# Fillers that put every large on-chip buffer at a multiple of 64 bytes

## Chip, core and metric

The program runs on one core of a Trainium2 chip. The metric is device time in microseconds (us) for one execution; the median of several runs counts. The engines are TensorE (PE, with its weight loads shown as PEld), VectorE (DVE), ScalarE (ACT), GpSimd (POOL) and SyncE (SP), whose queue issues all transfers between device memory and the on-chip memory (SBUF).

## What is computed

Two blocks follow each other on one sequence of 256 tokens with 1024 features, all in float32. The first block has two attention layers, the second two layers that mix a convolution with a gated delta rule; the first of those ends in a dense feed-forward network, the second in a mixture of eight experts. Cut to its skeleton:

```python
def first_block(x, c, ...):
    for l in range(2):
        u = x * (1 + scale) + shift            # from c @ w_ada
        h = split_cols(u @ w_in)               # 19 projections
        mix = concat(dsa(h), forgetting_attention(h), nsa(h))
        y = (mix * silu(h["gate"])) @ w_out
        x = layer_norm(ALPHA * x + (1 + gate) * y)

def second_block(x, ...):
    for l in range(2):
        h = x @ w_in
        y_conv = silu(layer_norm(conv31(h_val * sigmoid(h_gate))))
        y_dn = chunk_gated_delta_rule(silu(conv4(q, k, v)), ...) * silu(z)
        x = layer_norm(ALPHA * x + concat(y_conv, y_dn) @ w_out)
        f = swiglu(x) if l == 0 else sum(combine[e] * swiglu_e(x) for e in range(8))
        x = layer_norm(ALPHA * x + f)
```

## The kernel before

Everything is written for the raw engines: each has one program, in `build`, and they meet at semaphores. The order on each engine is the order of the code, written out by hand; no scheduler or pool decides anything. The weights come through a ring of 5 slots of 16 KB per partition (`ring`, filled at L675), SP waiting for the last user of a slot before it issues the next load. Activations lie transposed in `uT`, 128 features by 256 tokens eight times; `x` holds the tokens in rows, and the rows of the layer norms come into `lng` and `lnb` (L660, L661).

The stages, in order of time: the adaptive shift and scale (to about 35 us), two attention layers (to about 530 us), the first mixer (to about 740 us), the dense network (to about 930 us), the second mixer (to about 1130 us), and the experts (to the end). In the mixers DVE runs a convolution of 31 taps (L2474: each tap multiplies `hpad` from element t on by a number from `cvec` and adds to `cacc`), one of 4 taps (L2489, `qkvpad` into `qkv`), and the doubling of a triangular inverse in `sq` (L2540 to L2563), for which POOL multiplies a mask into `lev` (L2059). POOL also makes the cosine half of the rotations (L2041, `raw_*` into `rope_t2`).

The dense network and the experts split every float32 weight into two parts that TensorE takes in its fast format fp32r. ACT copies the high part (L1619, `ff_hi`, `his`), DVE subtracts it from the weight (L2148, L2650), and three products are added (L1402 to L1404, L1433; L1489 to L1491 for gate and up, L1506 and L1523 for down). For the experts the unit is a piece of 1 MB: 14 raw slots, of which 10 are the ring's and 4 are `more_raw`, and 3 high slots in `his`. SP reloads a slot (L719) once TensorE has used its piece. An expert takes 42 pieces of 12 products each, and eight experts run one after the other.

Buffers are taken by the helper `sb`, which calls `nc.sbuf_tensor`: a stack per partition, each size rounded up to 32 bytes. Four groups, opened and closed one after the other, share the room behind the common buffers: `first` (attention), `second` (mixers), `third` (dense), `fourth` (experts).

```python
        def sb(name, shape, dtype=fp32):
            return place[0].enter_context(nc.sbuf_tensor(name, shape, dtype))
```

Of the kernel before, what the change touches and what calls it, by code (L numbers as in the profile page):

```python
# [8 lines left out]
P = 128  # L9
# [50 lines left out]
D_FE = 3584  # L60
KE = D_FE // P

RING = 5
SLOT = KD * 512
FE_PART = 512
# [275 lines left out]
def build(nc, A, out_dram):  # L341
    fp32, fp32r = mybir.dt.float32, mybir.dt.float32r
# [13 lines left out]

    loads, load_at, loaded, counts = [], {}, {}, [0] * RING

    def add_load(name, k, width, *src):

        n = len(loads)
        load_at[name] = n
        counts[n % RING] += 16 * len(src)
        loaded[name] = counts[n % RING]
        loads.append((name, k, width, src))
# [40 lines left out]
    ctx = ExitStack()  # L406
    with ctx:
        def sb(name, shape, dtype=fp32):
            return place[0].enter_context(nc.sbuf_tensor(name, shape, dtype))

        place = [ctx]
        semaphores = {}
# [6 lines left out]
        shared = ExitStack()  # L419
        place[0] = shared  # L420
        ring = sb("ring", [P, RING, SLOT])
        uT = sb("uT", [P, KD, T])
        shared.close()
        place[0] = ctx
        ring_r = sb("ring_r", [P, RING, SLOT], fp32r)
        uT_r = sb("uT_r", [P, KD, T], fp32r)
        const, const2 = sb("const", [P, NCONST]), sb("const2", [P, NCONST2])
# [4 lines left out]
        lnst = sb("lnst", [P, NT, 2, 6])  # L432
        lnmv = sb("lnmv", [P, NT, 4])
# [102 lines left out]
        place[0] = raws  # L536
        more_raw = sb("more_raw", [P, RAWS - 2 * RING, PIECE])
        raws.close()
# [2298 lines left out]
```

How the kernel before makes its waits and increments, by code:

```python
        def take(pe, job):  # L570
            if job.free_before:
                pe.wait_ge(bank_free[job.bank], job.free_before)
            return bank[job.bank]
# [1 line left out]
        def filled(eng, job):  # L576
            eng.wait_ge(bank_full[job.bank], job.fill)
            return bank[job.bank]
# [1 line left out]
        def weights(pe, name):  # L581
            n = load_at[name]
            pe.wait_ge(slot_loaded[n % RING], loaded[name])
            _, k, width, _ = loads[n]
            return ring[:, n % RING, 0:k * width].rearrange("p (k n) -> p k n", k=k)
# [37 lines left out]
        def copied(eng, job):  # L624
            eng.wait_ge(bank_free[job.bank], job.free_after)
# [5 lines left out]
            def link(ins):  # L632
                count[0] += 1
                ins.then_inc(sem, 1)
                eng.wait_ge(sem, count[0])
# [11 lines left out]
            def slot_free(sp, name):  # L647
                what = name[-1]
                if what.startswith("down") and what != f"down{NDOWN - 1}":
                    sp.wait_ge(S("down_used"), int(what[4:]) + 1)
                else:
                    j = jobs[(*name[:-1], LAST_USE[what])]
                    sp.wait_ge(bank_full[j.bank], j.fill)
# [1 line left out]
            def norm_rows(sp, q, g, b):  # L656
                if q:
                    sp.wait_ge(S("x_ready"), NT * q)
                sp.dma_start(lng[:, :], g.partition_broadcast(P)).then_inc(S("norm_rows"), 16)
                sp.dma_start(lnb[:, :], b.partition_broadcast(P)).then_inc(S("norm_rows"), 16)
# [107 lines left out]
            def done(ins, j):  # L769
                ins.then_inc(bank_full[j.bank], 1)
```

## Time and profile before

| | us |
|---|---|
| median of 3 runs | 2152.03 |
| lowest, highest | 2149.94, 2154.01 |
| the profiled execution: its time | 2157.44 |
| the profiled execution: its span, first to last instruction | 2154.8 |

| engine | busy us | share of the span |
|---|---|---|
| PE | 2088.3 | 97% |
| PEld | 1665.9 | 77% |
| DVE | 1510.5 | 70% |
| ACT | 1006.0 | 47% |
| POOL | 50.9 | 2% |

Busy time counts instructions, not how well they use the engine. The mean granted clock of TensorE is 0.974 of full speed. The chain that ended last is followed back from the last instruction to whatever released each step; its shares tell which engine a saved microsecond has to be saved on.

### The profile page before, as it was taken

The page shows a single profiled execution, that of the slowest core. Times are in us where ns is not written, and L with a number is a line of the kernel's source. Part 1 is how long each engine was busy: PE and PEld are TensorE (multiplying, and loading weights), DVE is VectorE, ACT ScalarE, POOL GpSimd, SP SyncE. Part 2 cuts the span into 40 slices and gives each one's busy share as a digit, 9 for nine tenths or more (in the row PEclk, how much of TensorE's full clock was granted, in tenths as well). Part 3 has the DMA queues.
Part 4 walks back from the last instruction along what each step waited for, and adds up shares of the span by engine and source line. Part 5 has one row for each costly group of instructions (what it writes and reads, how often), then busy time and mean ns, then how long its engine had stood idle before and what let it go on. Part 6 is the DMA issues. An engine that isn't in the chain of part 4 may idle for free.

```text
span 2154.8 us, 28044 instructions
## 1 busy us (share of the span) xinstructions
PE 2088.3 (97%) x10596; PEld 1665.9 (77%) x10596; DVE 1510.5 (70%) x1837; ACT 1006.0 (47%) x1082; POOL 50.9 (2%) x56
## 2 busy tenths in 40 slices
PE   7999999999998999999889999999999999999996
PEld 4786677756876799888747888888888888888885
DVE  4565434554597445438848888898888889888887
ACT  1121312122133334313236777777777777677674
POOL 0000000000011000000200000000000000000000
PEclk9998999999999999999988999999999999999999
DMA  9844043611621265452127999999999999999990
GB/s 356 279 140 159 30 146 99 226 43 38 217 79 40 92 202 196 172 183 81 44 107 291 395 355 368 347 355 372 330 374 337 367 346 355 376 327 375 333 368 20
DMA packets 238710, 502.18 MB, mean 233 GB/s; under 512 B 11275, under 2 KB 53027, under 8 KB 238627
## 3 DMA queue, kind: packets, MB, share of 16 engines
q1 hardware_dynamic: 238626, 501.03, 65.0%
q8 instruction: 57, 0.93, 0.2%
q14 instruction: 27, 0.21, 0.0%
HBM read 499.96 MB, written 1.05 MB: 233 GB/s over the span
## 4 chain that ended last, share of the span: by engine, by line
PE 89%; DVE 7%; ACT 2%; issue 1%; DMA 0%; SPq 0%; DVEq 0%; ACTq 0%
PE bank L1506 12%; PE bank L1489 9%; PE bank L1491 9%; PE bank L1490 9%; PE bank L757 6%; PE bank L1196 6%; PE bank L989 3%; PE bank L1064 3%; PE bank L765 3%; PE bank L1166 3%; PE bank L1433 3%; PE bank L1172 2%; PE bank L1404 2%; PE bank L1403 2%; PE bank L1402 2%; PE bank L1368 2%
## 5 line engine op out<-in xcount | busy, mean ns | idle before, releaser
L2650 DVE TENSOR_TENSOR ring_r<-ring,his 128x2048 fp32r<-128x2048 f32 x240 | 548.7, 2290 | 77.9 <-ACT his L1619 77.2
L1619 ACT ACTIVATE his<-ring 128x2048 fp32r<-128x2048 f32 x240 | 460.2, 1918 | 127.5 <-PE bank L1491 74.7
L1489 PE MATMUL bank<-his,xe_hi 128*128 128x512 f32 x896 | 354.1, 395 | 0.2 <-DVE ring_r L2650 0.2
L1491 PE MATMUL bank<-his,xe_lo 128*128 128x512 f32 x896 | 349.5, 390 | 0.0
L1490 PE MATMUL bank<-ring_r,xe_hi 128*128 128x512 f32 x704 | 274.2, 389 | 0.0
L2650 DVE TENSOR_TENSOR more_raw_r<-more_raw,his 128x2048 fp32r<-128x2048 f32 x96 | 219.7, 2290 | 27.5 <-ACT his L1619 27.4
L1619 ACT ACTIVATE his<-more_raw 128x2048 fp32r<-128x2048 f32 x96 | 184.2, 1919 | 54.6 <-PE bank L1506 29.1
L1489 PEld LDWEIGHTS bank<-his,xe_hi 128*128 128x128 f32 x896 | 168.2, 188 | 37.0 <-DVE ring_r L2650 3.3
L1491 PEld LDWEIGHTS bank<-his,xe_lo 128*128 128x128 f32 x896 | 168.2, 188 | 35.9
L1490 PEld LDWEIGHTS bank<-ring_r,xe_hi 128*128 128x128 f32 x704 | 132.3, 188 | 26.7
L1196 PE MATMUL bank<-uT,ring 128*128 128x256 f32 (+1 forms) x768 | 149.1, 356 | 0.0
L757 PE MATMUL bank<-uT,ring 128*128 128x256 f32 (+4 forms) x688 | 145.5, 368 | 0.0
L1196 PEld LDWEIGHTS bank<-uT,ring 128*128 128x128 f32 x768 | 130.6, 198 | 15.3 <-issue 0.5
L1506 PE MATMUL bank<-his,he_hi 128*128 128x512 f32 x440 | 136.3, 391 | 0.0
L1506 PE MATMUL bank<-his,he_lo 128*128 128x512 f32 x440 | 135.6, 389 | 0.0
L757 PEld LDWEIGHTS bank<-uT,ring 128*128 128x128 f32 (+3 forms) x688 | 114.4, 184 | 27.4 <-issue 6.5
L2474 DVE SCALAR_TENSOR_TENSOR cacc<-hpad,cvec,cacc 128x256 f32<-128x256 f32 x240 | 109.7, 529 | 0.1
L2148 DVE TENSOR_TENSOR ring_r<-ring,ff_hi 128x2048 fp32r<-128x2048 f32 (+1 forms) x34 | 74.2, 2226 | 49.4 <-ACT ff_hi L1619 49.4
L1402 PE MATMUL bank<-uT_r,ff_hi 128*128 128x256 f32 (+1 forms) x384 | 108.6, 283 | 0.0
L1404 PE MATMUL bank<-uT_r,ring_r 128*128 128x256 f32 (+1 forms) x384 | 108.2, 282 | 0.0
L1403 PE MATMUL bank<-u_lo,ff_hi 128*128 128x256 f32 (+1 forms) x384 | 108.2, 282 | 0.0
L1619 ACT ACTIVATE ff_hi<-ring 128x2048 fp32r<-128x2048 f32 (+1 forms) x34 | 61.4, 1858 | 85.2 <-PE bank L1404 57.0
(439 smaller groups left out, 3093.4 us busy)
## 6 DMA issues: line engine op xcount, KB each, us to landing
ring<-in_moe_w_gate_dram SPq DMA_DIRECT2D x96, 1024.0 KB, 5.2
ring<-in_moe_w_up_dram SPq DMA_DIRECT2D x80, 1024.0 KB, 5.3
ring<-in_moe_w_down_dram SPq DMA_DIRECT2D x64, 1024.0 KB, 4.9
more_raw<-in_moe_w_down_dram SPq DMA_DIRECT2D x48, 1024.0 KB, 5.0
ring<-in_w_in_dram SPq DMA_DIRECT2D x16, 2048.0 KB, 11.4
more_raw<-in_moe_w_up_dram SPq DMA_DIRECT2D x32, 1024.0 KB, 5.2
ring<-in_w_ada_dram SPq DMA_DIRECT2D x12, 2048.0 KB, 10.8
ring<-in_w_out_dram SPq DMA_DIRECT2D x8, 2048.0 KB, 9.6
```

What stands on the lines that cost most here:

```text
L757: last = mm(b[0:n, to + tokens.start:to + tokens.stop], w[:, k, a:a + n], uT[:, k, tokens], start=(k == 0), stop=(k == KD - 1))
L1196: last = mm(b[:, f * T + tokens.start:f * T + tokens.stop], w[:, k, a:a + P], uT[:, k, tokens], start=(k == 0), stop=(k == KD - 1))
L1402: mm(o, hi[:, k, a], u_hi[:, k, tokens], start=(k == 0), stop=False)
L1403: mm(o, hi[:, k, a], u_lo[:, k, tokens], start=False, stop=False)
L1404: last = mm(o, lo[:, k, a], u_hi[:, k, tokens], start=False, stop=(k == KD - 1))
L1489: mm(bank[b][:, :], xe_hi[:, k, :], hi[:, kk, :], start=(k == 0), stop=False)
L1490: mm(bank[b][:, :], xe_hi[:, k, :], lo[:, kk, :], start=False, stop=False)
L1491: last = mm(bank[b][:, :], xe_lo[:, k, :], hi[:, kk, :], start=False, stop=(k == KD - 1))
L1506: last = mm(bank[6 + c][:, :], a[:, k, :], w[:, kk, 512 * c:512 * c + 512], start=(q == 0 and k == 0 and a is he_hi and w is hi), stop=(q ...
L1619: return go(out, in_, ACT.Copy, scale=scale)
L2474: ins = stt(cacc[:, f, :], src, w, cacc[:, f, :], ALU.mult, ALU.add)
L2650: tt(piece_lo(s), piece_raw(s), piece_hi(s).bitcast(fp32), ALU.subtract).then_inc(S("lo_ready"), 1)
```

## The change

`sb` puts a filler of 32 bytes behind every buffer whose size, counted modulo 64, is between 1 and 32 bytes; since the allocator rounds to 32, such a buffer would end at an odd multiple of 32. Two small buffers, `lnst` (96 bytes) and `lnmv` (32 bytes), are left out of the rule and make 128 bytes together.

```diff
+LINE = 64
...
         def sb(name, shape, dtype=fp32):
-            return place[0].enter_context(nc.sbuf_tensor(name, shape, dtype))
+            made = place[0].enter_context(nc.sbuf_tensor(name, shape, dtype))
+            if name not in ("lnst", "lnmv") and 0 < math.prod(shape[1:]) * 4 % LINE <= LINE // 2:
+                place[0].enter_context(nc.sbuf_tensor(f"{name}_fill", [P, LINE // 8], fp32))
+            return made
```

16 fillers result. No instruction is added, removed, moved or changed in shape on any engine or queue; only start addresses differ. Where buffers start within a partition, in bytes modulo 256 (modulo 64 in brackets), in the built programs:

| buffers | before | now |
|---|---|---|
| ring, ring_r, uT, uT_r, const | 128 (0) | 128 (0) |
| const2, x, rows, vecs, lng, lnb | 96 (32) | 128 (0) |
| first: gate1p | 160 (32) | 0 (0) |
| first: raw_*, rot_*, rope_t2, ksS, kwS | 224 (32) | 64 (0) |
| first: dv, fq, fk, fv, vsw, ff, ident_r, causal_r, ff_r | 32 (32) | 128 (0) |
| first: sg, mix, isc, select_r | 192 (0) | 128 (0) |
| first: p_sb, pT, cmp_s | 0 (0) | 192 (0) |
| second: wba, cvrow, cvec | 128 (0) | 192 (0) |
| second: hpad | 160 (32) | 0 (0) |
| second: cacc, sig, qkvpad | 128 (0) | 0 (0) |
| second: qkv, sq, sz, ktok, kT, vb, kdec, decay, attnT, lev, S1 | 32 (32) | 192 (0) |
| third: ff_hi, u_lo, h_hi, h_lo, hs | 128 (0) | 192 (0) |
| fourth: more_raw, more_raw_r, his, xe_*, he_*, ye_*, total, pick | 128 (0) | 192 (0) |
| fourth: pickT | 160 (32) | 0 (0) |

Some views of a buffer start inside it: the normalized convolution `cn` lies in `sig`, the inverse's two tables X and XT in `sq`, its Y in `lev`, and Lw, LT and o in `qkvpad`.

## Rows read from the trace of the kernel before

**Rows 1.** The page: share of the span and TensorE's clock, then the chain.
```profile
PE 2088.3 (97%) x10596; PEld 1665.9 (77%) x10596; DVE 1510.5 (70%) x1837; ACT 1006.0 (47%) x1082; POOL 50.9 (2%) x56
...
PE 89%; DVE 7%; ACT 2%; issue 1%; DMA 0%; SPq 0%; DVEq 0%; ACTq 0%
```
**Rows 2.** Windows: us; busy us of PE, PEld, DVE, ACT, POOL; clock, DMA share, GB/s.
```profile
560.00:740.00 180.00, 167.66 (x922) 131.89 (x921) 141.30 (x283) 56.82 (x108) 16.60 (x12) 0.93 0.27 87
...
1320.00:1440.00 120.00, 119.93 (x560) 99.50 (x559) 105.20 (x67) 86.82 (x61) 0.00 (x0) 1.00 0.97 354
```
**Rows 3.** The chain in order of time (start us, us, what): two expert rounds.
```profile
1254.06 1.93 ACT his L1619
...
1344.72 5.44 PE bank L1506 x24
...
1378.37 1.93 ACT his L1619
```
**Rows 4.** Line L2474, convolution taps 1 to 13 of the second mixer (ns: min/median/max).
```profile
L2474 DVE SCALAR_TENSOR_TENSOR cacc<-hpad,cvec,cacc x52: 474/480/485, 973.8 to 1008.6; 128x256 f32<-128x256 f32 x52
```
**Rows 5.** Groups by line and shape, DVE: busy us, mean ns of one.
```profile
L2631 DVE TENSOR_TENSOR hs<-bank,hs 128x512 f32<-128x512 f32 x11 | 7.6, 692 | 56.0 <-PE bank L1404 56.0
...
L2563 DVE TENSOR_TENSOR sq<-sq,bank 128x512 f32<-128x512 f32 x44 | 29.0, 684 | 11.7 <-PE bank L1172 11.7
```
**Rows 6.** Groups by line and shape, ACT, 512 elements from PSUM.
```profile
L1619 ACT ACTIVATE lev<-bank 128x512 f32<-128x512 f32 x24 | 14.3, 597 | 65.9 <-PE bank L1172 65.7
L1619 ACT ACTIVATE uT<-bank 128x512 f32<-128x512 f32 x21 | 11.9, 596 | 47.1 <-PE bank L830 24.6 <-PE bank L1177 18.1 <-PE bank L1154 4.3
...
L1619 ACT ACTIVATE sg<-bank 128x512 f32<-128x512 f32 x8 | 4.7, 592 | 0.0
```
**Rows 7.** Groups by line and shape, PE, products of 128 columns.
```profile
L1196 PE MATMUL bank<-uT,ring 128*128 128x128 f32 x256 | 29.2, 275 | 0.0
...
L1172 PE MATMUL bank<-kT,qkv 128*128 128x128 f32 x32 | 3.9, 275 | 0.0
```
**Rows 8.** Groups by line and shape, PE, dense network.
```profile
L1402 PE MATMUL bank<-uT_r,ff_hi 128*128 128x256 f32 x320 | 90.7, 283 | 0.0
...
L1433 PE MATMUL bank<-ff_hi,h_hi 128*128 128x512 f32 x88 | 27.2, 390 | 0.0
...
L1402 PE MATMUL bank<-uT_r,ff_hi 128*128 128x128 f32 x64 | 18.0, 281 | 0.0
```

**Rows 9.** DMA issues of the page: KB each, median us from issue to landing.
```profile
ring<-in_moe_w_gate_dram SPq DMA_DIRECT2D x96, 1024.0 KB, 5.2
ring<-in_moe_w_up_dram SPq DMA_DIRECT2D x80, 1024.0 KB, 5.3
...
more_raw<-in_moe_w_up_dram SPq DMA_DIRECT2D x32, 1024.0 KB, 5.2
```
**Rows 10.** DMA view of 1200 to 1320 us: GB/s in slices of 3 us.
```profile
GB/s 388 386 404 408 386 386 386 399 409 404 408 389 386 388 387 386 386 386 403 403 389 339 109 384 388 400 350 380 391 385 144 395 306 371 397 388 229 382 378 395
```
**Rows 11.** The chain in the first mixer, 618 to 640 us.
```profile
618.50 0.61 DVE sq L2540
...
619.13 0.70 DVE sq L2541
...
619.85 1.68 DVE sq L2540
...
621.55 1.65 DVE sq L2541
...
627.86 1.91 DVE qkv L2489 x2
...
629.79 1.89 DVE qkv L2489 x2
...
631.71 0.88 DVE qkv L2489 x2
...
634.98 3.69 DVE cacc L2474 x5
...
639.31 0.87 DVE cacc L2474 x2
```
**Rows 12.** Line L2059, POOL in the mixers (ns: min/median/max).
```profile
L2059 POOL TENSOR_TENSOR lev<-qkvpad,const x24: 1262/1448/1756, 619.7 to 1062.8; 128x512 f32<-128x512 f32 x24
```
**Rows 13.** Groups by line and shape, POOL: mean ns of one.
```profile
L2041 POOL TENSOR_TENSOR rope_t<-raw_iq,const 128x512 f32<-128x512 f32 x2 | 2.5, 1266 | 132.0 <-ACT raw_iq L1619 132.0
```

## The prediction

> **What bounds the kernel.** I read the page first. TensorE is busy for 97% of the span, and 89% of the chain that ended last is TensorE's, 7% DVE's, nothing that counts is a transfer's [rows 1]. Then the windows, to see where this is not one number: in the experts TensorE is busy for 119.93 of 120 us at full clock, with the transfers in flight 97% of the time at 354 GB/s; in the first mixer it is busy for 167.66 of 180 us and DVE for 141.30, so there DVE is waited for [rows 2]. Then the chain in order of time: the experts repeat every 1378.37 - 1254.06 = 124.31 us, of which 24 fast products take 5.44 us, 227 ns each from start to start [rows 3]. An expert has 42 pieces, so a piece takes 124.31 / 42 = 2.96 us, and its 12 products alone 12 x 0.227 = 2.72. Eight experts are 995 us, nearly half of the whole.
>
> So there are two places where an address could cost or give time: the products of the experts and of the dense network, through TensorE, and the mixers, through DVE.
>
> **The change, part by part.** It moves addresses and nothing else: no instruction, wait or transfer is new, and each queue keeps its order. The sum is therefore (number of accesses to moved buffers) x (what the new address changes in one). The 16 fillers themselves cost no time, since nothing writes them.
>
> *What stays.* `ring`, `uT` and `const`, from which all projections read, don't move at all. The buffers of the dense network and of the experts move by 64 bytes, but stood at a multiple of 64 already. What the change is about, an odd multiple of 32 turned into a multiple of 64, happens in `x`, `lng`, `lnb`, `const2`, in about half of the attention's buffers and in most of the mixers'.
>
> *DVE.* The convolution is the best probe that the trace has: tap t reads `hpad` from 4t bytes further on, and its four rows lie 1144 bytes apart, while `cacc` stays put. Taps 1 to 13 thus read from 52 addresses at many distances from a multiple of 64, and all 52 took 474 to 485 ns, median 480 [rows 4]. Nothing steps by more than 11 ns, and a start at a multiple of 64 gets no better than the rest. Of 512 elements, one operand from PSUM and the other read and written in place, `sq` (an odd multiple of 32) took 684 ns and `hs` (a multiple of 64) 692 [rows 5]. Cost taken: 0. Bound: 8 ns of 692, 1%, either way. DVE has 7% of the chain, 151 us, so at most 1.5 us.
>
> *ACT.* 512 elements out of PSUM took 597 ns into `lev` (odd), 596 into `uT` and 592 into `sg` (both multiples of 64) [rows 6]. Cost taken: 0; at most 5 ns of 597, on 2% of the chain: 0.4 us.
>
> *TensorE before the experts.* The 128-column products took 275 ns both from `uT` and `ring` (multiples of 64) and from `kT` and `qkv` (both odd) [rows 7]. Cost taken: 0. Here the odd multiple of 32 is shown to cost nothing.
>
> *TensorE in the dense network and the experts.* Here the row to compare with is missing: all of `ring_r`, `his`, `more_raw_r`, `xe`, `he` stood 128 bytes past a multiple of 256, and all but `ring_r` now stand 192 past. The nearest rows are those of the paragraph above, where operands at 32 and at 128 past a multiple of 256 are equally fast. I take 0 and keep 1 ns per product as the bound in both directions: 8 x 42 x 12 = 4032 products are 4.0 us, and the dense network's 3 x (320 + 64 + 88) = 1416 products [rows 8] 1.4 us more: 5.4 us.
>
> *POOL.* The mixers' multiplication took 1262 ns at the least [rows 12] with its input in `qkvpad` (a multiple of 64), that of the rotations 1266 with input and output both odd [rows 13]. So the input's place is worth 4 ns. Where the medians are higher than this, at 1448, DVE and POOL hold each other up; the order that leads to that is not touched. Cost taken: 0. The case in which all three operands are multiples of 64 has no row; it is the faster rival below.
>
> *Transfers.* 96 of the 336 pieces land in `more_raw`, at 5.2 us from issue to landing where pieces of the same size into `ring` have 5.2 and 5.3 [rows 9]. The ring doesn't move, `more_raw` goes from 128 to 192 past a multiple of 256. When the queue is full it moves 386 to 388 GB/s for long stretches [rows 10], 1.0486 MB / 387 = 2.71 us a piece, against the 2.96 that TensorE needs. So an expert leaves 42 x (2.96 - 2.71) = 10.5 us spare, and whatever the transfers lose is hidden up to there: 10.5 us over 12 pieces, 0.87 us or 32% on each piece into `more_raw`. That TensorE is busy for all but 0.07 of 120 us [rows 2] says that the cover holds now. If it went, TensorE would be late next. Cost taken: 0.
>
> [...]
>
> **The sum:** 0 in every term. The profiled execution took 2157.44 us, of which 2154.8 are its span; it lies 5.4 us, 0.25%, above the median of the three runs, so I forecast the next profiled one near 2155 and the median, which is asked for, at 2152.0. A measurement of this kernel can tell about 0.2%, 4.3 us, from no change.
>
> **Rivals.**
> - *TensorE's fast reads mind the new place (slower).* The place is L1489 to L1506 and L1402 to L1433, where one operand of most products now starts 192 past. It decides at once, since TensorE has no slack there: 0.8 ns per product is 4.3 us. Were each 5% longer, 11 ns on 227, the 4032 products would cost 46 us and the dense network, most of whose products are half as long, some 10: 2208. For it: no row shows a fast product at another place. Against it: the start-to-start time is the same 227 ns whatever slot and operand, and the slow format shows no such thing [rows 3, 7]. Chance 0.04.
> - *The transfers bind (slower).* From +32% per piece into `more_raw`; at +50%, 12 x 1.36 - 10.5 = 5.8 us per expert, 46 over eight: 2198. [...] Chance 0.01.
> - *POOL's multiplication gets shorter (faster).* In the mixers POOL holds DVE up on the chain: L2540 takes 1.68 us in place of 0.61, L2541 1.65 in place of 0.70, a pair of L2489 1.89 in place of 0.88 [rows 11]. That is 1.07 + 0.95 + 1.01; the pair before it adds 1.03, and five taps at 3.69 us in place of 5 x 0.435 add 1.51: 5.6 us. If the holding went altogether in both mixers, 11.1 us would go: 2140.9. It decides from the 4.3 us on, when the 1262 ns fall by more than a third, and no row hints at that [rows 12, 13]. Chance 0.04.
> - *The change doesn't do what it says.* The start addresses are listed above, and all but `lnmv` and the fillers are multiples of 64. But for the half of the time that the experts take, and for the projections, they were before; there it does nothing, which is no change again. It is part of the forecast.
>
> **How the numbers follow.** No change 0.91, slower rivals 0.05, faster rival 0.04. An unlucky median moves 0.01 to either side: faster 0.05, same 0.89, slower 0.06. The range takes in the three runs (2149.9 to 2154.0), and on top the bound of 1 ns per product (2152.0 + 5.4 = 2157.4) and below it the least with which the faster rival would count (2152.0 - 4.3 = 2147.7): 2147.7 to 2157.4.
>
> **What the changed profile would show.** Right: L2474, taps 1 to 13, still at a median of 480 ns; L1506 x24 at 5.44 us; the experts' period 124.3 us; pieces into `more_raw` at about 5.2 us; L2059 no lower than 1262; TensorE's clock and the mixers' windows as before. Wrong: a period of 125 us or more, with the products longer (first rival) or with TensorE waiting for transfers (second); L2059's least well under 1200 and fewer L2540, L2541, L2489 beyond 1.4 us (third). Were the mixers' windows shorter with the same instruction times, then something in how DVE and POOL take turns moved that I hold for untouched.

## The result, and the profile after

| | before | after |
|---|---|---|
| median, us (8 runs each, taken together) | 2154.43 | 2159.53 |
| lowest to highest | 2149.94 to 2157.21 | 2157.24 to 2162.36 |
| ratio after / before, 95% interval | | 1.0024 [1.0014, 1.0035] |
| the profiled execution: time, span | 2157.44, 2154.8 | 2159.22, 2157.1 |
| mean granted TensorE clock | 0.974 | 0.976 |

The change costs 5.1 us; the interval reaches from 3.0 to 7.5 us. Lines behind L409 have numbers higher by 4 in the changed kernel: L1506 is L1510 there, L1489 to L1491 are L1493 to L1495, L1402 to L1404 are L1406 to L1408, L1433 is L1437.

First the page of the changed kernel: busy time, the chain's shares, and three rows of its DMA issues.

```profile
PE 2091.8 (97%) x10596; PEld 1659.6 (77%) x10596; DVE 1511.0 (70%) x1837; ACT 1007.1 (47%) x1082; POOL 51.0 (2%) x56
...
PE 92%; DVE 6%; ACT 1%; issue 1%; DMA 0%; SPq 0%; DVEq 0%; ACTq 0%
...
ring<-in_moe_w_gate_dram SPq DMA_DIRECT2D x96, 1024.0 KB, 5.2
ring<-in_moe_w_up_dram SPq DMA_DIRECT2D x80, 1024.0 KB, 5.2
...
more_raw<-in_moe_w_up_dram SPq DMA_DIRECT2D x32, 1024.0 KB, 5.2
```

TensorE is busy for 3.5 us more with as many instructions; DVE, ACT and POOL stand within 1.1 us of [rows 1], and the transfers land after the same 5.2 us [rows 9]. Next the windows, columns as in [rows 2].

```profile
560.00:740.00 180.00, 167.53 (x923) 131.86 (x922) 140.52 (x280) 56.81 (x108) 16.84 (x12) 0.93 0.25 82
...
1320.00:1440.00 120.00, 119.98 (x555) 98.75 (x554) 104.02 (x62) 86.07 (x60) 0.00 (x0) 1.00 0.96 350
```

The mixer is as it was. In the experts TensorE is still busy for all of the 120 us, at full clock, but gets through 555 products where it got through 560, and the transfers follow with 350 GB/s in place of 354. So TensorE doesn't wait: its products have become longer. The chain of the changed kernel in order of time (start us, us, what) says which.

```profile
1323.81 5.55 PE bank L1510 x24
...
1340.82 5.44 PE bank L1510 x24
...
1357.73 5.55 PE bank L1510 x24
...
1374.76 5.49 PE bank L1510 x24
...
1466.09 5.44 PE bank L1510 x24
```

The 24 products of L1510 now come in two kinds: 5.44 us, as in [rows 3], and 5.55 us; the row of 5.49 begins with a piece of the long kind and ends with one of the short. From one of the short ones to the same one of the next expert the chain takes 1466.09 - 1340.82 = 125.27 us, where [rows 3] had 124.31. The timeline shows what sets the two kinds apart (start us, us, operation; "x2" is the product for either half of the columns). One full round of six products, in the kernel before with the low part in `more_raw_r`, and in the changed one with it in `ring_r`:

```profile
1345.01 0.61 PE L1506 MATMUL bank<-more_raw_r,he_hi 128*128 128x512 f32 x2
1345.47 0.62 PE L1506 MATMUL bank<-his,he_lo 128*128 128x512 f32 x2
1345.92 0.62 PE L1506 MATMUL bank<-his,he_hi 128*128 128x512 f32 x2
1346.37 0.39 PE L1506 MATMUL bank<-more_raw_r,he_hi 128*128 128x512 f32 x1
```
```profile
1358.03 0.62 PE L1510 MATMUL bank<-ring_r,he_hi 128*128 128x512 f32 x2
1358.49 0.62 PE L1510 MATMUL bank<-his,he_lo 128*128 128x512 f32 x2
1358.95 0.62 PE L1510 MATMUL bank<-his,he_hi 128*128 128x512 f32 x2
1359.42 0.62 PE L1510 MATMUL bank<-ring_r,he_hi 128*128 128x512 f32 x2
```

A round takes 1346.37 - 1345.01 = 1.36 us, and with `ring_r` 1359.42 - 1358.03 = 1.39. Read so from the start times of all products, and taken as medians, with the later runs beside them ("three" and "six" are a round of gate or up, and of down, in ns; the period in us; the last column from the start of the experts' first product to that of their last, in us):

| kernel | three, ring | three, more_raw | six, ring | six, more_raw | dense three | dense six | period of an expert | all experts |
|---|---|---|---|---|---|---|---|---|
| before | 680 | 680 | 1360 | 1360 | 360 | 1360 | 124.30 | 991.6 |
| after | 687 | 680 | 1387 | 1360 | 353 | 1387 | 125.28 | 999.4 |
| 64 bytes ahead of third and fourth | 687 | 680 | 1387 | 1360 | 353 | 1387 | 125.25 | 999.2 |
| fillers in first and second alone | 680 | 680 | 1360 | 1360 | 360 | 1360 | 124.34 | 991.9 |
| all buffers by 64 | 680 | 680 | 1360 | 1360 | 360 | 1360 | 124.30 | 991.5 |
| 32 bytes ahead of third and fourth | 695 | 680 | 1380 | 1360 | 353 | 1380 | 125.59 | 1001.9 |
| 256 bytes ahead of fourth | 680 | 680 | 1360 | 1360 | 360 | 1360 | 124.30 | 991.6 |
| `more_raw` alone by 64 | 680 | 697 | 1360 | 1380 | 360 | 1360 | 124.80 | 995.6 |
| `u_lo` alone by 128 | 680 | 680 | 1360 | 1360 | 353 | 1360 | 124.33 | 991.8 |
| the change, all distances back at 0 | 680 | 680 | 1360 | 1360 | 360 | 1360 | 124.30 | 991.7 |

The two upper rows hold the whole result. An expert has 704 / 8 = 88 threes from the ring and 8 down pieces of 2 sixes in it: 88 x 7 + 16 x 27 = 1048 ns, against 980 ns by which its period grew; eight experts make 7.8 us. The dense network's 44 sixes cost 44 x 27 = 1.2 us, and its 320 threes, 6.6 ns shorter on average, give back 2.1 us; from its first product to its last it took 198.0 us in place of 199.1, 1.1 less. That is 7.8 - 1.1 = 6.7 us, inside the interval of 3.0 to 7.5.

The two profiled spans differ by 2.3 us only. The rest went in two stages in which the granted clock of the two executions differs. Here are 120 to 330 us, in the attention layers, of the kernel before and of the changed one:

```profile
120.00:330.00 210.00, 207.44 (x1034) 142.77 (x1033) 95.35 (x244) 40.85 (x134) 7.41 (x8) 0.95 0.33 113
```
```profile
120.00:330.00 210.00, 207.40 (x1046) 141.33 (x1045) 95.28 (x244) 41.03 (x134) 7.41 (x8) 0.97 0.33 113
```

The mean granted clock was 0.95 here before and 0.97 after (a mean over stretches at full and at half clock: in the kernel before it was 0.50 from 172 to 178 us and 1.00 from 180 to 188 us), and by the start times of the same instructions the changed kernel leaves the stage 2.7 us ahead. From the dense network's end to the experts it gains another 1.6 us; the clock from 1130 to 1200 us was 0.89 before and 0.94 after. 6.7 - 2.7 - 1.6 is 2.4, which is the 2.3 but for rounding. The kernel with 64 bytes ahead of `third` and `fourth`, whose attention and mixers stand where they stood, gains the same 1.6 us in its profile, so this gain is no effect of the fillers.

### The profile page after: what moved, and what is told of

Its sections match the earlier page's. It is cut to its first block, busy times and chain, and to the rows that moved or that the text cites. A ratio compares the mean times of both kernels' runs of the same rounds, so it can differ in the third digit from the quotient of the medians.

```text
span 2157.1 us, 28044 instructions
## 1 busy us (share of the span) xinstructions
PE 2091.8 (97%) x10596; PEld 1659.6 (77%) x10596; DVE 1511.0 (70%) x1837; ACT 1007.1 (47%) x1082; POOL 51.0 (2%) x56
## 4 chain that ended last, share of the span: by engine, by line
PE 92%; DVE 6%; ACT 1%; issue 1%; DMA 0%; SPq 0%; DVEq 0%; ACTq 0%
PE bank L1510 14%; PE bank L1493 10%; PE bank L1494 9%; PE bank L1495 9%; PE bank L761 6%; PE bank L1200 6%; PE bank L1068 3%; PE bank L993 3%; PE bank L769 3%; PE bank L1170 3%; PE bank L1437 3%; PE bank L1176 2%; PE bank L1407 2%; PE bank L1406 2%; PE bank L1408 2%; PE bank L1372 2%
## 5 line engine op out<-in xcount | busy, mean ns | idle before, releaser
L1493 PE MATMUL bank<-his,xe_hi 128*128 128x512 f32 x896 | 355.2, 396 | 0.1
L1495 PE MATMUL bank<-his,xe_lo 128*128 128x512 f32 x896 | 349.8, 390 | 0.0
L1493 PEld LDWEIGHTS bank<-his,xe_hi 128*128 128x128 f32 x896 | 168.3, 188 | 38.3 <-DVE ring_r L2654 2.6
L1495 PEld LDWEIGHTS bank<-his,xe_lo 128*128 128x128 f32 x896 | 168.2, 188 | 37.8
L1510 PE MATMUL bank<-his,he_hi 128*128 128x512 f32 x440 | 137.3, 393 | 0.0
L1510 PE MATMUL bank<-his,he_lo 128*128 128x512 f32 x440 | 136.6, 392 | 0.0
L1406 PE MATMUL bank<-uT_r,ff_hi 128*128 128x256 f32 (+1 forms) x384 | 108.0, 281 | 0.0
L1408 PE MATMUL bank<-uT_r,ring_r 128*128 128x256 f32 (+1 forms) x384 | 106.3, 277 | 0.0
```

Source lines behind the costliest of these rows:

```text
L1406: mm(o, hi[:, k, a], u_hi[:, k, tokens], start=(k == 0), stop=False)
L1408: last = mm(o, lo[:, k, a], u_hi[:, k, tokens], start=False, stop=(k == KD - 1))
L1493: mm(bank[b][:, :], xe_hi[:, k, :], hi[:, kk, :], start=(k == 0), stop=False)
L1495: last = mm(bank[b][:, :], xe_lo[:, k, :], hi[:, kk, :], start=False, stop=(k == KD - 1))
L1510: last = mm(bank[6 + c][:, :], a[:, k, :], w[:, kk, 512 * c:512 * c + 512], start=(q == 0 and k == 0 and a is he_hi and w is hi), stop=(q ...
```

## The experiments

The theory after these readings: what counts is not where a buffer begins but how far, modulo 256 bytes, the buffers lie apart that TensorE reads in fast products one after another. `ring_r`, `uT_r`, `his`, `more_raw_r`, `xe_*`, `he_*` and the dense network's own buffers all stood at 128 past a multiple of 256, at distance 0; the change moved all of them but `ring_r` and `uT_r` by 64. Its rivals: the place itself counts (192 is worse than 128); the cost lies in the attention and the mixers, whose odd buffers moved; the clock.

**Which groups.** The first kernel moves the groups `third` and `fourth` by 64 bytes and nothing else.

```diff
         third = ExitStack()
         place[0] = third
+        sb("room3", [P, 16])
...
         fourth = ExitStack()
         place[0] = fourth
+        sb("room4", [P, 16])
```

> Before, with 64 free bytes in front of the groups third and fourth and no other filler: dense network and experts stand 64 bytes further from the ring, attention and mixers as before. Distance theory (TensorE's fast products get longer when buffers read one after the other lie 64 bytes apart within 256): everything the change did to the experts comes back, a period of 125.2 us per expert in place of 124.3, six down products with a ring piece 1.387 us in place of 1.360, three gate/up products 0.687 in place of 0.680, three gate/up products of the dense network 0.353 in place of 0.359; total 4 to 7 us over before. Rival (the aligned buffers of attention and mixers, or their loads, cost the time): period 124.3 and total as before.

Measured: 2159.93 us against 2154.45, ratio 1.0028 [1.0016, 1.0039]. The chain has the two kinds of L1506 (L1508 here) again:

```profile
1342.55 5.44 PE bank L1508 x24
...
1359.46 5.55 PE bank L1508 x24
...
1376.49 5.49 PE bank L1508 x24
```

All six kinds of round are those of the changed kernel, and the total is 5.5 us over before. (The dense three of the kernel before, 0.359 us in the expectations, is 0.360.) So these 64 bytes are the whole of it. The second kernel puts fillers into `first` and `second` (attention and mixers) alone, by a list `filled_up` that is filled ahead of `first` and emptied ahead of `third`; the common buffers, `third` and `fourth` stay where they were.

```diff
-            return place[0].enter_context(nc.sbuf_tensor(name, shape, dtype))
+            made = place[0].enter_context(nc.sbuf_tensor(name, shape, dtype))
+            if filled_up and 0 < math.prod(shape[1:]) * 4 % 64 <= 32:
+                place[0].enter_context(nc.sbuf_tensor(f"{name}_fill", [P, 8], fp32))
+            return made
...
+        filled_up.append(1)
         place[0] = first
...
+        filled_up.clear()
```

> Before, with the fillers only inside the groups first and second, where the buffers of attention and mixers now start at multiples of 64; dense network and experts exactly as before. Distance theory: period 124.3 us, total within 2 us of before. Rival (aligned buffers of attention and mixers cost the time): 4 to 7 us over before.

Measured: 2156.55 us, ratio 1.0015 [1.0006, 1.0024], with every kind of round as before and a period of 124.34 us. The time in the experts and the dense network is gone, but 0.15% stay, just beyond the 2 us that were expected, for which I found no instruction. What comes of it stands at the end of this section.

**Place or distance.** The third kernel moves everything by 64 bytes, the ring too: the same new places for `his`, `xe` and `he` as in the changed kernel, at the old distances.

```diff
+        sb("room", [P, 16])
         ring = sb("ring", [P, RING * SLOT])
```

> Before, with 64 free bytes in front of the ring: every buffer moves by 64 bytes, so all distances stay and every buffer of the experts, the ring too, stands 192 past a multiple of 256. Distance theory: period 124.3 us, dense gate/up 0.359, total within 2 us of before. Rival (a start 192 past a multiple of 256 is itself dear): all pieces at 1.387 and 0.687, those of more_raw too, so 10 to 14 us over before.

Measured: 2154.71 us, ratio 1.0003 [0.9993, 1.0012]; all rounds and the period as before. The place itself counts for nothing (at most 0.12%, by the interval), which the distance theory wants. The fourth kernel takes the disputed cost by itself: TensorE alone, on zeros, in the order of L1489 to L1491 and of L1506, with one of the operands moved by 0 to 256 bytes. It computes nothing of the reference.

```python
def cycle(kind, k, by, n):
    if kind == "up":
        for w, m in (("hi", "hi"), ("hi", "raw"), ("lo", "hi")):
            mm(bank[0][:, 0:n], still_at(w, k, by["w"]), data(m, k, 0, by, n), start=True, stop=True)
    ...
```

> TensorE alone, computing none of the reference (zeros are stored): the experts' pattern of products on zeros, 36 products per setting, a short product from a tile named gap between two settings. Three buffers: high part (moving), raw part (moving), activations (stationary); one at a time is moved by 0, 4, 8, 16, 32, 48, 64, 96, 128, 160, 192, 224, 256 bytes. In order: gate/up pattern with 512 columns moving raw, stationary, high; down pattern the same three; then gate/up with 256 columns moving raw, stationary, stationary and high, high. Distance theory: 36 products take 36 x 0.227 = 8.16 us with all at distance 0; moving raw by 64 costs about 2% in the down pattern and 1% in gate/up, with 256 columns some distance makes it faster by about 1.7%; the same numbers without any other engine at work. Rival (other engines' accesses to SBUF collide with TensorE's and the distance between buffers sets how): all settings take the same time here. Open, to be read: which pair of buffers counts, and whether it repeats every 64, 128 or 256 bytes.

Its timeline, with the low part ("raw") moved by 4, 32, 128, 192 and 256 bytes; each row holds twelve threes, and the next sweep begins behind the last (moved by 0 again):

```profile
40.54 8.60 PE L52 MATMUL bank<-moving,still 128*128 128x512 f32 x36
...
65.97 8.63 PE L52 MATMUL bank<-moving,still 128*128 128x512 f32 x36
...
99.92 8.56 PE L52 MATMUL bank<-moving,still 128*128 128x512 f32 x36
...
116.78 8.52 PE L52 MATMUL bank<-moving,still 128*128 128x512 f32 x36
...
133.59 8.43 PE L52 MATMUL bank<-moving,still 128*128 128x512 f32 x36
...
141.89 8.43 PE L52 MATMUL bank<-moving,still 128*128 128x512 f32 x36
```

At 256 the row is as short as at 0. From the start times, a three, and a six of the down kind, take:

| low part moved by | 0 | 4 | 16 | 32 | 64 | 96 | 128 | 160 | 192 | 224 | 256 |
|---|---|---|---|---|---|---|---|---|---|---|---|
| three, ns | 680 | 696 | 697 | 700 | 697 | 693 | 694 | 693 | 687 | 694 | 680 |
| six, ns | 1360 | 1393 | 1387 | 1387 | 1380 | 1393 | 1387 | 1400 | 1387 | 1380 | 1360 |

In the changed kernel the high part went up by 64 and the ring's low part stayed, so the low part lies 192 on, modulo 256: 687 and 1387 ns, which is what the kernel has. TensorE alone shows it, so it is neither a transfer nor another engine at its side. With the stationary operands moved instead, 16 bytes cost nothing (680 and 1360), but 4 bytes 696 and 1395, and 64 bytes 700 and 1400.

The same run tries a three with 256 columns, where distance 0 is among the slow settings: 360 ns with all at 0, and 340 to 365 in the others. The shortest has both stationary operands moved by 64 bytes. Here are the rows of twelve threes with the stationary operands at 0 and at 64; read from the ninth product on, a three takes 360.0 and 340.0 ns:

```profile
747.58 4.55 PE L52 MATMUL bank<-moving,still 128*128 128x256 f32 x36
...
773.82 4.34 PE L52 MATMUL bank<-moving,still 128*128 128x256 f32 x36
```

**Forecasts by the table.** With 32 in place of 64 bytes the low part lies 224 on; with 256 bytes it lies at 0 again.

```diff
-        sb("room3", [P, 16])
+        sb("room3", [P, 8])
...
-        sb("room4", [P, 16])
+        sb("room4", [P, 8])
```

> Before, with 32 free bytes in front of the groups third and fourth in place of 64. The run of products alone had, with the raw part moved against the rest by 224 bytes of 256 (the same distance), 0.6935 us for three gate/up products in place of 0.680 and 1.380 for six down products in place of 1.360; moved by 192 (the change) it had 0.687 and 1.387, which are the very numbers of the changed kernel. Distance theory: ring pieces at 0.6935 and 1.380, pieces of more_raw at 0.680 and 1.360; an expert has 88 gate/up threes and 16 down sixes from the ring, so 88 x 13.5 + 16 x 20 ns = 1.5 us longer per expert, 12 us over eight, a total 9 to 13 us over before (the dense network may give back up to 2). Rival (what counts is whether a start is a multiple of 64 or not, with a price of its own): some other cycle, the same for ring and more_raw.

Measured: 2162.46 us against 2154.13, ratio 1.0051 [1.0032, 1.0069]. The short and the long kind of L1506:

```profile
1341.68 5.44 PE bank L1508 x24
...
1358.71 5.57 PE bank L1508 x24
...
1467.27 5.44 PE bank L1508 x24
```

The six is 1380, as forecast, the three 695 for a forecast of 693.5, and the period 1467.27 - 1341.68 = 125.59 us. Half the distance costs more than the whole, 1.3 us per expert in place of 1.0. The medians lie 8.3 us apart, somewhat under the 9 to 13 that were forecast. The trace has the same sum: the experts take 10.3 us more, and the dense network gives back 1.9.

> Before, with 256 free bytes in front of the group fourth. Distance theory: distances count modulo 256, so every cycle as before (0.680 and 1.360), period 124.3 us, total within 2 us. Rival (any distance counts, or where in SBUF the buffers lie): period above 124.7 us.

Measured, with `sb("room4", [P, 64])` at the head of `fourth` as its only edit: 2154.04 us, ratio 1.0003 [0.9992, 1.0013], rounds and period as before. The move is four times that of the change, and costs the experts nothing (the dense network's buffers stayed where they were).

**All distances.** Two kernels with TensorE alone, which compute nothing of the reference, try 512 settings each: three operands in steps of 32 bytes, the fourth fixed. The first takes the dense network's order with 256 columns, and at its end ordinary float32 products; the second the experts' gate and up with 512.

> TensorE alone on zeros, computing none of the reference. First the dense network's gate/up pattern, 256 columns: stationary high, high, ring; moving high, low, high. The ring stays at 0, the other three buffers stand at all of 0, 32 to 224 bytes: 512 settings of 27 products. Then ordinary float32 products of 512, 256 and 128 columns, the stationary or the moving buffer moved by 0, 4, 16, 32, 64, 96, 128, 192 bytes. Distance theory: three products take 0.360 us with all at 0, the slowest or nearly; the best settings 0.340 or less, as the run before showed with both stationary buffers moved by 64; the settings of the changed kernel (high stationary 64, moving high 0, moving low 64) 0.353. The float32 products show no step over 1% at any distance, which would be why attention, mixers and projections didn't change. Rival: float32 products move by 2% and more as well.

> The same for the experts' gate/up pattern with 512 columns: the ring part stays at 0, the high part, the high and the low activations at all of 0, 32 to 224 bytes: 512 settings of 18 products. Distance theory: all at 0 gives 0.680 us for three, the least of all or within 1% of it; most others 0.687 to 0.713. If some setting lies clearly under 0.680, a layout of the experts that beats the kernel before follows from it: 1% is 8 us.

With 512 columns a three takes 680.0 ns with all at distance 0, and in no other of the 512 settings: the next best has 685.3, the median one 696.3, the worst 710.3. (All are read from the ninth product on.) So the experts' gate and up before stood at the best of these places, and any move of one operand alone by 32 to 224 bytes had to cost. With 256 columns it is the other way round: all at 0 takes 360.0 ns, and only 7 of the 512 settings take longer; the median one takes 353.5, the change's 355.0, the best (weight high by 128, both parts of the activations by 64) 344.7. The 0.340 or less of the forecast wasn't reached: with the four operands as far apart as in the 340.0 of the run before (here both parts of the activations by 192), the sweep has 353.3, and with the low activations alone by 64 the two runs have 360.0 and 353.3. With 256 columns the distances alone thus don't settle the time. That most settings are shorter than distance 0 is where the changed kernel got its 2.1 us back. And ordinary float32 products, nine of 512 columns in a row, which the trace has as 18 products: the row of 7.97 us below came 15 times in 16, with either operand moved by 0 to 192 bytes against the other, the sixteenth with 7.98. In fp32r moving the stationary operands by 64 bytes cost 3% (700 ns for 680); here it costs nothing (7.97 us both times). How far the moving operands of successive ordinary products lie apart wasn't varied.

```profile
1726.00 7.97 PE L62 MATMUL bank<-moving_f,still_f 128*128 128x512 f32 x18
...
1796.53 7.98 PE L62 MATMUL bank<-moving_f,still_f 128*128 128x512 f32 x18
```

**The mirror.** If the distance counts, moving `more_raw` alone has to spoil its own pieces and leave the ring's alone.

```diff
         place[0] = fourth
+        sb("room4", [P, 16])
...
+        sb("room5", [P, 48])
```

(The first stands ahead of `more_raw`, the second behind it, so that what follows is 256 bytes on.)

> Before, with more_raw and more_raw_r alone moved by 64 bytes (64 free bytes in front, 192 behind); every other buffer of the experts stays at distance 0 from the ring. This is the mirror of the change, in which the ring's pieces became slow and those of more_raw did not. By the run of products alone (raw part moved by 64): more_raw pieces 0.697 us for three gate/up products and 1.380 for six down products, ring pieces 0.680 and 1.360. Distance theory: per expert 24 x 17 + 12 x 20 ns = 0.65 us, 5 us over eight; total 3 to 6 us over before. Rival (buffers 192 past a multiple of 256, or the transfers into more_raw, are the cost): as in the change, ring pieces slow.

Measured: 2157.80 us against 2155.77, ratio 1.0009 [1.0000, 1.0018]. The chain, with an expert's period from the first row to the last, 124.81 us:

```profile
1344.34 5.53 PE bank L1508 x24
...
1361.23 5.44 PE bank L1508 x24
...
1378.04 5.52 PE bank L1508 x24
...
1469.15 5.53 PE bank L1508 x24
```

Short and long have changed places: pieces from `more_raw` take 697 and 1380 ns, those of the ring 680 and 1360. The sizes are the table's at 64. By 24 threes and 12 sixes an expert should have grown by 0.65 us and grew by 0.50; in the trace all eight take 4.0 us more. The medians show 2.0, less than the 3 to 6 that were forecast, and the interval's upper end is 3.9. The end of this section says why the medians show less.

**Two versions by the theory.** One leaves the experts at distance 0 and moves only `u_lo`, the low part of the dense network's activations, by 128 bytes (`rows` moves into `first` to make room). The other is the changed kernel with 192 bytes ahead of `third` and of `fourth`: every buffer at a multiple of 64, and all distances at 0.

```diff
         place[0] = third
+        sb("room3", [P, 32])
         u_lo = sb("u_lo", [P, KD, T], fp32r)
+        sb("room5", [P, 32])
```

> Before, with u_lo alone at another distance, 128 bytes (free bytes in front of it and behind it; rows moves into the group first to make the room, a whole 512 bytes, so no other distance changes modulo 256). The run of products alone gave 0.351 us for three gate/up products of 256 columns at this setting in place of 0.360. Distance theory: 320 threes x 9 ns = 2.9 us less, all in the dense network's gate/up part; its down products 1.360 and the experts' period 124.3 us as before; total 1.5 to 4 us under before. Rival (that gain shows on TensorE alone only): 0.359 stays, total as before.

Measured: 2150.34 us against 2154.86, ratio 0.9987 [0.9975, 0.9999]. The dense three takes 353.4 ns, as in the changed kernel, where the isolated products had 350.7 for this setting and 355.0 for the change's: they give the direction, and the size only to within 3 ns. From 780 to 840 us TensorE has 511 products (changed kernel 512) where the kernel before had 502; this version's row and then the one of before, columns us, PE busy, clock, DMA share, GB/s:

```profile
780.00:840.00 60.00, 60.00 (x511) 1.00 0.58 189
```
```profile
780.00:840.00 60.00, 60.00 (x502) 1.00 0.56 183
```

320 threes by 6.6 ns are 2.1 us, 2.9 were forecast, and the dense network took 196.9 us in place of 199.1. That is inside the interval of 0.2 to 5.4; the 4.5 us between the medians are more than any instruction accounts for. It is the fastest of all kernels tried.

```diff
         place[0] = third
+        sb("room3", [P, 48])
...
         place[0] = fourth
+        sb("room4", [P, 48])
```

> The changed kernel with all its fillers, and 192 free bytes in front of third and fourth (rows again in first), so that everything starts at a multiple of 64 and the distances from the ring are back at 0 modulo 256. Distance theory: every cycle and the period as before, total within 2 us of before. Rival (the fillers in attention and mixers, the loads of x or the norm rows cost something as well; the version with fillers in first and second alone was at +0.15%): 2 to 5 us over before at a period of 124.3.

Measured: 2153.26 us against the same 2154.86, ratio 0.9997 [0.9987, 1.0006]. L1506 (L1512 here) has only its short kind:

```profile
1344.86 5.44 PE bank L1512 x24
...
1361.67 5.44 PE bank L1512 x24
...
1469.14 5.44 PE bank L1512 x24
```

This kernel has all that the change does, its alignment and its fillers, and none of its cost. So the alignment is worth nothing here in either direction (from 2.8 us less to 1.3 more, by the interval), and the distance is all that the change had. It also has every filler of the second experiment, whose 0.15% it doesn't show; the two intervals just touch.

**The clock in the small differences.** The span of an execution and its mean granted clock go together: 0.001 less of the clock goes with about 1.5 us more. So the kernels are best compared at one clock. These are the spans of all executions with a mean of 0.974, in us, each beside the kernel before that ran with it:

| kernel | before | this kernel |
|---|---|---|
| 64 bytes ahead of third and fourth | 2153.5 to 2155.1 (7) | 2158.7 to 2159.7 (2) |
| fillers in first and second alone | 2153.5 to 2155.1 (7) | 2153.5 to 2155.2 (7) |
| `more_raw` alone by 64 | 2153.6 to 2154.7 (7) | 2157.6 to 2158.5 (3) |
| `u_lo` alone by 128 | 2153.7 to 2154.9 (8) | 2152.0 to 2152.2 (2) |
| the change, all distances back at 0 | 2153.7 to 2154.9 (8) | 2154.6 to 2154.9 (2) |

The 0.15% of the second experiment are gone: nine of its 11 executions had a mean clock of 0.974 or less, against 7 of 23 of the kernel before. `more_raw` costs about 3.9 us, which is the trace's 4.0, and `u_lo` gains about 2.2. Why an execution gets one clock or another, and whether the fillers have a part in it, isn't shown.

## Why the prediction was wrong

The forecast was 2152.0 us in a range of 2147.7 to 2157.4 with 0.89 on no change; it came out at 2159.53, slower by 0.24%, beyond the range. Of the 7.5 us between forecast and result, 2.4 are the kernel before itself, whose median over eight runs is 2154.43 where the three runs had 2152.03; 5.1 are the change.

*The step that failed* is "TensorE in the dense network and the experts", where I took 0 and kept 1 ns per product as the bound. Its error was in what it compared. It asked whether a product that reads at some address is slow, and answered with ordinary float32 products at 32 and at 128 past a multiple of 256 [rows 7]. Those rows could not answer. Both pairs, `uT` with `ring` and `kT` with `qkv`, stood at distance 0. And they are of another format: moving the stationary operands by 64 bytes cost nothing in ordinary products of 512 columns (7.97 us the row both times) and 3% in fp32r (700 ns for 680).

And the quantity was wrong: the address of one buffer, where the distance between two counts. The prediction had this distance before it, since it says that all of these buffers stood at 128 and all but `ring_r` moved to 192, and made nothing of it. That the experts' fast products all took the same 227 ns [rows 3] was read as a sign that TensorE doesn't care; it only showed that every one of them stood at distance 0. Nor could the bound of 1 ns come from a row. The one kind of row that could have warned was overlooked: the experts' sums go back to the tokens in 64 fast products of 512 columns (L1476, L1477), whose operands did stand apart before the change, `pickT` at 160 and `ye_hi`, `ye_lo` at 128 past a multiple of 256. From the timeline of before:

```profile
1410.68 0.39 PE L1477 MATMUL bank<-ye_lo,pickT 128*128 128x512 f32 x1
...
1411.84 0.39 PE L1489 MATMUL bank<-his,xe_hi 128*128 128x512 f32 x1
```

Five products take 1411.84 - 1410.68 = 1.16 us, 232 ns each. Within a run of them every step is 229 to 235 ns but for two in which TensorE waited; none is the 227 of [rows 3]. Their order is another one, so this is a hint and no measurement of the distance.

Measured, the cost is 980 / 504 = 1.9 ns per product of the experts, from 0 in a piece of `more_raw` to 27 / 6 = 4.5 ns in a down piece of the ring. The term taken at 0 with a bound of 4.0 us came to 7.8 in the experts; the dense network's, with a bound of 1.4, came to -1.1.

*Its rival* "TensorE's fast reads mind the new place" had the lines and the sign right, also that TensorE has no slack there (busy for 119.98 of 120 us) and that the time would begin to count at 0.8 ns per product. The sign named for it, a period of 125 us or more with longer products, is what the profile shows. It had the wrong mechanism: a new place alone costs nothing (all buffers by 64: 1.0003). Its chance of 0.04 was too small: only rows of another kind spoke against it, and those of L1476 and L1477 for it. And it looked for a loss in the dense network, too, whose gate and up became faster by 6.6 ns in 360.

*DVE, ACT, POOL, TensorE before the experts: right.* All taken at 0. Of the changed kernel, the convolution and POOL's multiplication (ns: min/median/max), then one ACT group and one PE group of the attention by line and shape:

```profile
L2478 DVE SCALAR_TENSOR_TENSOR cacc<-hpad,cvec,cacc x44: 475/479/485, 976.5 to 1004.0; 128x256 f32<-128x256 f32 x44
...
L2063 POOL TENSOR_TENSOR lev<-qkvpad,const x24: 1272/1462/1777, 616.9 to 1059.0; 128x512 f32<-128x512 f32 x24
...
L1623 ACT ACTIVATE lev<-bank 128x512 f32<-128x512 f32 x24 | 14.3, 597 | 67.6 <-PE bank L1176 67.4
...
L1057 PE MATMUL bank<-vsw,pT 128*128 128x64 f32 x144 | 18.3, 268 | 0.0
```

479 ns for 480 [rows 4] and 597 for 597 [rows 6]. The PE group is one whose two operands changed their distance: `vsw` went from 32 to 128 and `pT` from 0 to 192, and its products take 268 ns for 268 and follow each other every 112 ns as before. POOL's least is 1272 ns for 1262 [rows 12], so the case without a row, all three operands at multiples of 64, is not the faster one, and the third rival falls.

*Transfers: right in size and cover.* `more_raw` moved from 128 to 192 past a multiple of 256 and its pieces land after 5.2 us as before [rows 9]. A difference under the 0.1 us in which the landing time is given isn't shown by that; the cover, up to 0.87 us on each piece into `more_raw`, would have hidden it.

*"The change doesn't do what it says"* was said to mean no change. It did what it says, and besides something that it doesn't say: it moved two groups against a third buffer.

What would have shown it blind is only the question which buffers keep their distance. The size could not be read from the trace of before, but the 2% of L1476 and L1477 asked for a rival with a chance well over 0.04 and a range that reaches further up.

Still open: why TensorE minds the distance. The runs show that a move of 256 bytes is the same as none (680 and 1360 ns), that the format matters (a move of 64 bytes adds 20 ns to 680 in fp32r and nothing to 7.97 us in ordinary float32) and the columns (all at 0 is the best with 512, and with 256 only 7 of 512 settings are worse), and that no other engine is needed (687 and 1387 ns on TensorE alone). They don't show what inside it or the memory collides.

## What to carry to other kernels

A filler, an alignment or a new small buffer moves everything behind it against everything ahead of it. Where TensorE is the bound and reads several buffers in turn in fp32r, write down the distances modulo 256 bytes before and after; with products of 512 columns keep them at 0, as far as the orders tried here tell (680 ns for three there, 685 to 710 elsewhere), and look for the change's effect in the start-to-start time of a full round, not in the mean duration of one product. Where the granted clock scatters from one execution to the next, as here from 0.974 to 0.978, compare executions at the same clock. Rows that all stand at one distance bound nothing, however many products agree; look for the few that stand at another.

## What the runs showed of the hardware

- Three fp32r products of 512 columns in turn took 680 ns with all operands a multiple of 256 bytes apart, and from 685 to 710 in the 511 other settings tried, in steps of 32 bytes. The best is an island for the moving operands: 4 bytes off on the low part cost 16 ns (696 for 680).
- With 256 columns the same three took 360 ns at distance 0 and between 344.7 and 365.8 in the 511 others, so there distance 0 is one of the worse settings. In another run they took 340.0 with both stationary operands moved by 64 bytes, and in this one 353.3 where the moving ones were moved by 192 instead, which makes the same distances.
- The penalty isn't in proportion to the distance: between the medians, 32 bytes cost the kernel 8.3 us, 64 bytes 5.5, and 256 bytes (the experts' buffers alone) none.
- Ordinary float32 products took 7.97 us for nine of 512 columns at every distance tried between their two operands but one, which had 7.98.
- Moving the stationary operands of three products of 512 columns by 16 bytes was free, by 4 and 32 it wasn't (680, 696 and 699 ns).
- The mean granted clock of one kernel's executions ran from 0.974 to 0.978 on one chip, and the span from 2155.1 us down to 2146.7 with it.
